# A hybrid decoder step in fp32: transposed triangular inverse by DVE block turns, and the tile order of the in projection

**Profile.** One profiled execution on the slowest core, in us unless ns is written; L12 is line 12 of the kernel. 1 busy time (PEld: TensorE's weight loads), 2 busy tenths in 40 slices (PEclk: granted clock), 3 DMA queues, 4 the chain that ended last, 5 costly groups with the idle time before them and its releaser, 6 DMA issues.

```text
span 2147.2 us, 40561 instructions
## 1 busy us (share of the span) xinstructions
PE 1899.6 (88%) x16248; PEld 1653.0 (77%) x16248; DVE 957.6 (45%) x1777; ACT 703.4 (33%) x1438; POOL 269.1 (13%) x450
## 2 busy tenths in 40 slices
PE   3999797897999999997996968984799999999983
PEld 3777566775999999996774657863689989989772
DVE  3269631524333233324596414322553735718434
ACT  3221342413222132222213423311543634617432
POOL 1028320300000000010085202001000000000001
PEclk9999897798999999998998977896899999999995
DMA  8455320022555355523342200203668869779663
GB/s 308 158 177 178 112 83 13 3 84 98 165 168 175 112 172 163 184 105 114 138 138 74 83 22 3 74 10 117 221 199 276 283 215 332 240 236 322 193 242 132
DMA packets 88028, 328.70 MB, mean 153 GB/s; under 512 B 10595, under 2 KB 11203, under 8 KB 86563
## 3 DMA queue, kind: packets, MB, share of 16 engines
q1 hardware_dynamic: 79778, 295.18, 41.1%
q0 software_dynamic: 5120, 20.43, 2.6%
q10 hardware_dynamic: 2944, 10.49, 1.4%
HBM read 276.59 MB, written 49.46 MB: 152 GB/s over the span
## 4 chain that ended last, share of the span: by engine, by line
PE 78%; POOL 7%; DVE 6%; issue 4%; ACT 2%; DMA 2%; SPq 0%; POOLq 0%; ACTq 0%; DVEq 0%
PE PB L815 10%; PE PB L817 9%; PE PB L816 9%; PE PB L1002 8%; PE PB L1003 7%; PE PB L953 7%; PE PB L950 7%; POOL TMP L2243 4%; PE PB L951 3%; POOL XA L2244 3%; PE PB L690 1%; PE PB L991 1%; PE PB L442 1%; PE PB L706 1%; PE PB L992 1%
## 5 line engine op out<-in xcount | busy, mean ns | idle before, releaser
L1002 PE MATMUL PB<-hT,ring 128*128 128x288 f32 x864 | 289.0, 417 | 18.9 <-ACT hT L1534 18.3
L1003 PE MATMUL PB<-hT,ring 128*128 128x288 f32 x864 | 284.1, 411 | 0.0
L815 PE MATMUL PB<-HH,VH 128*128 128x288 f32 x704 | 209.7, 298 | 17.6 <-DVE HL L1891 15.9
L1002 PEld LDWEIGHTS PB<-hT,ring 128*128 128x128 f32 x864 | 164.9, 194 | 67.0 <-ACT hT L1534 18.8
L950 PE MATMUL PB<-XX,UH 128*128 128x512 f32 (+3 forms) x704 | 213.0, 370 | 1.5 <-DVEq L1983 1.5
L816 PE MATMUL PB<-HL,VH 128*128 128x288 f32 x704 | 208.8, 297 | 0.0
L817 PE MATMUL PB<-HH,VL 128*128 128x288 f32 x704 | 208.0, 295 | 0.0
L1003 PEld LDWEIGHTS PB<-hT,ring 128*128 128x128 f32 x864 | 167.3, 194 | 47.2
L951 PE MATMUL PB<-XX,UL 128*128 128x256 f32 (+3 forms) x704 | 181.6, 258 | 0.0
L815 PEld LDWEIGHTS PB<-HH,VH 128*128 128x128 f32 x704 | 133.0, 189 | 18.2 <-issue 18.2
L950 PEld LDWEIGHTS PB<-XX,UH 128*128 128x128 f32 x704 | 132.1, 188 | 12.8 <-DVEq L1983 1.7
(11 more groups left out here) (482 smaller groups left out, 3646.9 us busy)
## 6 DMA issues: line engine op xcount, KB each, us to landing
SS<-in_w_ada SPq DMA_DIRECT2D x88, 512.0 KB, 5.8
ring<-in_moe_gu SPq DMA_DIRECT2D x88, 512.0 KB, 4.6
RX<-in_moe_gu SPq DMA_DIRECT2D x88, 512.0 KB, 4.6
ring<-in_w_in SPq DMA_DIRECT2D x48, 512.0 KB, 3.5
ring<-in_ffn_gu SPq DMA_DIRECT2D x46, 512.0 KB, 4.3
RX<-in_moe_dn SPq DMA_DIRECT2D x44, 512.0 KB, 4.6
ring<-in_moe_dn SPq DMA_DIRECT2D x44, 512.0 KB, 4.6
moe_in<-CO SPq DMA_DIRECT2D x30, 512.0 KB, 5.5
```

The lines of the kernel that those rows point to most:

```text
L815: pe.matmul(out, a[0], b[0], start=first, stop=False)
L1002: mm(main[:, 0:HN], w, rows(k)[:, 0:HN], start=(k == 0), stop=(k == KD - 1))
L1003: end = mm(rest[:, 0:HN], w, rows(k)[:, HN:T], start=(k == 0), stop=(k == KD - 1))
```

**Timings so far.**

| what | value |
|---|---|
| median of 3 runs | 2149.41 us (2148.02 to 2151.97) |
| profiled execution | 2149.24 us, its span 2147.2 us |
| mean granted TensorE clock | 0.923 of full speed |
| busy in the span: PE, PEld, DVE, ACT, POOL | 1899.6, 1653.0, 957.6, 703.4, 269.1 us |
| records: PE matmuls | 16248 |
| in projection, layer 0 and layer 1 | 54 to 275 us and 977 to 1194 us |
| chunk work of the delta rule with the inverse | 280 to 450 us and 1200 to 1370 us |

**Task.**

```python
proj = h @ p['w_in'][l]
a_val, a_gate, qkv, z, b_raw, a_raw, lru_x, lru_g = jnp.split(proj, ...)
# convolution branch
u = a_val * jax.nn.sigmoid(a_gate)
u, new_conv_a = causal_dwconv(u, s_conv_a, p['conv_a_w'][l])            # 31 taps
y_a = jax.nn.silu(layernorm(u + p['conv_a_b'][l], p['ln_a_g'][l], p['ln_a_b'][l]))
# delta rule branch: chunks, each with the inverse of a unit lower triangular matrix
tinv = lax.linalg.triangular_solve(lower + eye, eye, left_side=True, lower=True, unit_diagonal=True)
# recurrent branch
xc, new_conv_lru = causal_dwconv(lru_x, s_conv_lru, p['conv_lru_w'][l]) # 4 taps
log_a = -LRU_C * r * jax.nn.softplus(-lam)
a = jnp.exp(log_a)
b = jnp.sqrt(-jnp.expm1(2.0 * log_a)) * (i * x)                         # then a scan h = a h + b
y_c = rmsnorm(hs * jax.nn.gelu(lru_g), p['lru_norm'][l])
mix = jnp.concatenate([y_a, y_b, y_c], axis=-1) @ p['w_out'][l]
```

**Change tried.** Two things. **The inverse**: TensorE no longer makes T. It makes the transpose alone, and DVE turns its 32x32 blocks (`dve.transpose`) into T after each subtraction. Level 0 has no product any more. The waits and counts of the semaphore `p_pe` follow (`merge` in place of `inv`). **The in projection**: `TILES` and `PLACE` go, so that tiles run in the order of w_in: A_VAL, A_GATE, LRU_X, LRU_G, q/k/v. The small work behind the tiles moves with them: decay sums from p = 6 to 4, the four gates from p = 2 to 5 to two each at 7 and 8, the recurrent norm from 10 to 12, the layernorm sums from 15 and 16 to 14 and 15, the squares of q and k one place forward. DVE makes the gated input and `conv_a(0)` first, then the recurrent filters, `conv_a(1)` and the recurrence. ACT computes a by an exp with the scale LM[:, l, 0], made once at the start, and the reciprocal with one addition goes. GpSimd begins with the sample filter.

The core of the diff:

```diff
-TILES = tuple(range(LRU_X, QKV)) + tuple(range(LRU_X)) + tuple(range(QKV, M_IN))
-PLACE = {m: p for p, m in enumerate(TILES)}
...
-        t_out = lambda n: PB[BANK_INV[buf(n)]][:, P:3 * P].rearrange("p (a h c) -> p a h c", a=2, h=H)
+        t_out = lambda n: PB[BANK_INV[buf(n)]][:, P:2 * P].rearrange("p (h c) -> p h c", h=H)
...
-            if 2 <= p < 6:
-                c, a = (p - 2) // 2, p % 2
...
+            if p in (7, 8):
+                c = p - 7
+                for a in range(2):
+                    if 2 * c + a == 0:
+                        pe.wait_ge(S["small_ready"], 4 * l + 3)
+                        pe.wait_ge(S["in_small"], 16 * 8 * (l + 1))
+                    else:
+                        pe.wait_ge(S["lru_t"], 8 * l + 2 * c + a)
+                    pe.wait_ge(S["conv_l"], 4 * l + 2 * (c + 1))
+                    mm(PB[5][:, 0:HN], WL[:, a, c, :], XL[:, c, 0:HN], start=True, stop=True)
+                    mm(PB[6][:, 0:HN], WL[:, a, c, :], XL[:, c, HN:T], start=True, stop=True).then_inc(S["lru_g_pe"], 1)
...
-            if p in (15, 16):
+            if p in (14, 15):
...
-                if v == 0:
-                    pe.wait_ge(S["um_ready"], prep(l, n))
-                else:
-                    pe.wait_ge(S["t_done"], inv(l, n, v - 1) + 1)
+                pe.wait_ge(S["t_done"], inv(l, n, v - 1) + 1)
...
-                            mm(t_out(n)[quad(j), 0, hh, :], t[quad(j), 1, hh, :], pc[quad(j), hh, :], start=True, stop=True, tile_position=(j * Q, j * Q))
-                            end = mm(t_out(n)[quad(j), 1, hh, :], pc[quad(j), hh, :], t[quad(j), 1, hh, :], start=True, stop=True, tile_position=(j * Q, j * Q))
+                            end = mm(t_out(n)[quad(j), hh, :], pc[quad(j), hh, :], t[quad(j), 1, hh, :], start=True, stop=True, tile_position=(j * Q, j * Q))
...
-                    for n in members:
-                        power(n, v)
                     if v > 0:
+                        for n in members:
+                            power(n, v)
...
-                act.wait_ge(S["lru_t"], 6 * (l + 1))
+                act.wait_ge(S["lru_t"], 8 * l + 6)
+                for c in range(2):
+                    fn(lru_r[:, c, :], lru_r[:, c, :], ACT.Exp, scale=LM[:, l, 0, c:c + 1], bias=LM[:, l, 0, c:c + 1]).then_inc(S["lru_t"], 1)
                 fn(lru_b, lru_u, ACT.Sqrt).then_inc(S["lru_sqrt"], 1)
...
-            then(dve.tensor_scalar(tr, tz, 1.0, None, ALU.add))
-            then(dve.reciprocal(tr, tr))
+            ae, ti, tz, sq, hs = lru_r, lru_i, lru_u, lru_b, XL
+            then(dve.scalar_tensor_tensor(tz, ae, 1.0, tz, ALU.add, ALU.mult))
+            then(dve.scalar_tensor_tensor(sq, ae, 1.0, sq, ALU.add, ALU.mult))
             then(dve.tensor_scalar(tz, tz, -1.0, 1.0, ALU.mult, ALU.add))
...
             modulation(IN_BATCH[l])
+            conv_q(11)
...
-                dve.tensor_tensor(t[0:m, 1], eye, UM[buf(n)][0:m, 0], ALU.subtract)
-                dve.wait_ge(S["p_pe"], inv(l, n, 0) + 1)
-                dve.tensor_tensor(t[0:m, 0], eye, p_out(n)[0:m], ALU.subtract).then_inc(S["t_done"], 1)
+                then(dve.tensor_tensor(t[0:m, 1], eye, UM[buf(n)][0:m, 0], ALU.subtract))
+                dve.transpose(t[0:m, 0], t[0:m, 1]).then_inc(S["t_done"], 1)
...
-                    dve.tensor_tensor(t, t, t_out(n)[0:m], ALU.subtract).then_inc(S["t_done"], 1)
+                    then(dve.tensor_tensor(t[:, 1], t[:, 1], t_out(n)[0:m], ALU.subtract))
+                    dve.transpose(t[:, 0], t[:, 1]).then_inc(S["t_done"], 1)
...
-                for i in range(2):
-                    next_in(i)
-                    next_out(i)
```

More of the change, by code:

```diff
@@ L604, in power @@
                         for j in range(m // Q):
-                            end = mm(p_out(n)[quad(j), hh, :], UM[b][quad(j), v, hh, :], IDQ[quad(j), :] if v == 0 else TC[b][quad(j), 0, hh, :],
+                            end = mm(p_out(n)[quad(j), hh, :], UM[b][quad(j), v, hh, :], TC[b][quad(j), 0, hh, :],
                                      start=True, stop=True, tile_position=(j * Q, j * Q))
@@ L1129, in beside_act @@
                 fn(ELS[:], ELS[:], ACT.Exp).then_inc(S["small_exp2"], 1)
-            if p == 10:
+            if p == 11:
+                for c in range(2):
+                    act.wait_ge(S["lru_scan"], 2 * l + c + 1)
+                    fn(SQ[:, c, :], XL[:, c, :], ACT.Square).then_inc(S["yc_sq"], 1)
+            if p == 12:
                 act.wait_ge(S["yc_pe"], l + 1)
@@ L1151, in rows @@
                 fn(SQ[:, i, HN:T], PB[6][:, 0:HN], ACT.Copy).then_inc(S["l2_sq"], 1)
-            if p == 15:
+            if p == 13:
                 for i in range(3):
                     silu_of(i)
+            if p == 14:
+                silu_of(3)
+                silu_of(4)
                 for c in range(2):
@@ L1185, in beside_act @@
                 fn(SM[0:TS, 13, 16:20], sums_out[0:TS, 16:20], ACT.Sqrt, bias=EPSC[0:TS, 0:1]).then_inc(S["small_exp2"], 1)
+                silu_of(9)
                 silu_of(10)
+            if p == 19:
                 silu_of(11)
@@ L1665, in mixer_dve @@
                 dve.tensor_tensor(pv_s(hs[:, c, TP:T]), pv_s(hs[:, c, TP:T]), gs, ALU.mult).then_inc(S["lru_scan"], 1)
[L1666 to L1681 removed]
+            for i in range(3):
+                conv_q(i)
             dve.wait_ge(S["yc_sqrt"], 2 * (l + 1))
@@ L1686, in mixer_dve @@
                 dve.scalar_tensor_tensor(XL[:, c, :], hs[:, c, :], par("lru_norm", l, c), RS[:], ALU.mult, ALU.mult).then_inc(S["yc_ready"], 1)
-            conv_a(1)
-            for i in range(4):
+            for i in range(3, 6):
                 conv_q(i)
@@ L1693, in mixer_dve @@
                 dve.scalar_tensor_tensor(XA[:, c, HN:T], PB[6][:, 0:HN], -1.0 / 256, XA[:, c, HN:T], ALU.mult, ALU.add).then_inc(S["ln_sub"], 1)
-            for i in range(4, 8):
+            for i in range(6, 8):
                 conv_q(i)
@@ L1699, in mixer_dve @@
                 dve.tensor_tensor(XA[:, c, :], XA[:, c, :], RS[:], ALU.mult).then_inc(S["ln_done"], 1)
-            for i in range(8, 12):
+            for i in range(8, 11):
                 conv_q(i)
-            dve.wait_ge(S["conv_q"], 24 * (l + 1))
             dve.wait_ge(S["small_exp2"], 6 * (l + 1))
@@ L1764, in next_level @@
                     t = TC[b][0:m]
-                    dve.tensor_tensor(t, t, t_out(n)[0:m], ALU.subtract).then_inc(S["t_done"], 1)
+                    then(dve.tensor_tensor(t[:, 1], t[:, 1], t_out(n)[0:m], ALU.subtract))
+                    dve.transpose(t[:, 0], t[:, 1]).then_inc(S["t_done"], 1)
                 elif v == QLEVELS:
                     dve.wait_ge(S["pad_ready"], 4 * l + 1)
-                    dve.tensor_scalar(T64[b][quad(1), :, 0:Q], t_out(n)[quad(1), 0], -1.0, None, ALU.mult)
-                    for j in (0, 2):
-                        e = dve.tensor_scalar(TF[b][quad(j), :, (j + 1) * Q:(j + 2) * Q], t_out(n)[quad(j), 1], -1.0, None, ALU.mult)
-                    e.then_inc(S["t_done"], 1)
+                    for j in (2, 0):
+                        e = dve.tensor_scalar(TF[b][quad(j), :, (j + 1) * Q:(j + 2) * Q], t_out(n)[quad(j)], -1.0, None, ALU.mult)
+                    then(e)
+                    dve.transpose(T64[b][quad(1), :, 0:Q], TF[b][quad(0), :, Q:2 * Q]).then_inc(S["t_done"], 1)
                 else:
@@ L2171, in _ @@
             then(dve.tensor_scalar(LM[:, :, 5, :], LM[:, :, 5, :], 2.0, None, ALU.mult))
+            then(dve.tensor_scalar(LM[:, :, 0, :], LM[:, :, 5, :], -2.0, None, ALU.mult))
             for a, nm in enumerate(("lru_b_a", "lru_b_i")):
@@ L2275, in _ @@
                 pool.dma_start(io["n_ap"][l], UA[:, :, TP:AO]).then_inc(S["out_states"], 16)
-                for i in range(2, 14):
+                for i in range(14):
                     next_in(i)
```

119 lines of the change are left out of this document (52 added, 67 removed).

**After the run.** Change in run time: -3.6%.

The changed kernel takes 2073.78 us in the median of 4 runs (2071.39 to 2077.18), the kernel before 2150.69 (2148.02 to 2154.41): ratio 0.9642, 95% interval [0.9620, 0.9665]. Run again beside the last experiments it gave 2078.05 and 0.9653 [0.9631, 0.9674]. The forecast was 2072.

The account below looks back on a forecast made before the run. TensorE bounds the kernel, stalled by GpSimd's filter in the in projection and by instruction supply in the inverse. Gains of 33.6 + 43.5 = 77.1 us give 2072 us; own range 2060 to 2085, with rivals 2058 to 2096.

Parts of the forecast that it names:

- The stall: In projection, layernorm sums: TensorE's wait for GpSimd's sample filter, 15.3 and 19.7 us in layers 0 and 1, goes.
- The gates: In projection: the second of two gate products waits for ACT's tanh, 1.1 us twice a layer, loss 2.2.
- The turned sums: In projection: one set moves from behind tile 19, where GpSimd's tail hid it, to ahead of it; loss 1.2 us.
- DVE's queue: In projection: DVE's in-order work meets every hand-over to TensorE with 5 us or more to spare in both layers.
- rival C: In projection: DVE slips past its 5 us slack, TensorE waits 7 to 10 us a layer; 2089, chance 0.17 with E.
- The turn: Inverse: DVE's transpose of 32x32 blocks, 27 a layer, taken as 0.30 us each, 0.82 kept for the range.
- Rival B: Inverse gives half: turns cost 0.82 us, or gaps are latencies and stay; 2093 us, chance 0.21.
- Inverse, sum: Whole inverse, both groups and layers: 8.5 + 9.0 + 11.5 + 14.5 = 43.5 us gained.
- Group 0: Inverse, first group's stretch: 18.2 us in layer 0, gain 11.5; 20.6 us in layer 1, gain 14.5.
- 28 ns a record: Inverse: instruction supply limits TensorE at about 28 ns per weight load or matmul, one ratio in six stretches.
- my estimate by work: Inverse, group 1, levels 1 to 4: 18.75 us busy less 256 records at 15 ns is 14.9 us.
- The microsecond that I added for hand-overs: Inverse, group 1, levels 1 to 4: an us above the larger estimate, 15.3 by supply, making 16.3 us.

Follow-up runs that it names:

- the last experiments: Changed kernel with GpSimd's sample filter held up by 50 copies, 2097.77 us; with second gate products and chunk 0's diagonals moved, 2054.10 us.
- the second profile: The changed kernel profiled a second time, nothing altered; its pieces of in projection and inverse sum to 74.5 us less than before the change.
- two moves of a few lines: Changed kernel with each pair's second gate product inside the next tile, 2066.19 us; plus chunk 0's diagonals ahead of GpSimd's wait for tile 19, 2054.10 us.

**Why the prediction was right, and where its steps were not.**

- **The stall.** Right in all terms. It was 15.3 and 19.7 us, and in its place stand 19.8 and 11.7 us of slack, inside the 10 to 24 and 7 to 20 of the forecast. The filter took 90.8 us, between the 82.8 and 97 that I had bounded it by. Held up, it makes the stall again.
- **The gates.** 1.0 us for the 1.1 forecast, four times. Not foreseen: TensorE, no longer held up, reaches the modulation's weights before they have landed, 1.4 us in layer 0, about the 1.3 us that layer 0 is short of its term, and 3.4 in the second profile.
- **The turned sums**, a term of 1.2 us, show as the longer wait behind tile 19: 0.8 us in layer 0 and 1.0 in layer 1.
- **DVE's queue** (rival C). It stayed ahead everywhere. No wait of TensorE for a short filter, the norm root or the mean is in the list.
- **The turn.** 0.31 us for 0.30. But its size did not matter: twice as many cost nothing that can be measured. Rival B's sum, 0.52 us for each of 36 turns on the chain, had the wrong form: at 0.35 us more each, 54 of them cost nothing.
- **Inverse, sum.** 46.3 us by the pieces for 43.5, and 43.2 by the medians of the kernel with that part alone.
- **Group 0** is the mis-sized term, in both layers. I took 18.2 us for layer 0 and 20.6 for layer 1, because before the change it was 5 us slower there. By the same windows it took 19.6 in each, 1.4 more and 1.0 less. Up to level 5 it had been 28.0 and 32.8 us before; of the 4.8 between them 2.8 were gaps for instructions (8.6 and 11.4 us) and the rest TensorE's own time. The gaps shrank to 2.5 and 2.1 with the records. The two misses have opposite signs, which is luck for the sum.
- **28 ns a record** was right as a number and wrong as one cause. I took the one ratio in six stretches as the mark of one limit. In group 1 it is two. At the full clock TensorE has 2.69 us of work in a level and stands still for the rest; at half the clock nothing stands still, and 137 records take 4.05 us of TensorE's own work, which is 29.6 ns each by coincidence. The estimate of 15 ns a record of work mixed both: 64 records take 0.75 us at the full clock, 12 ns each, and 1.04 to 1.08 at half, 16 to 17. The forecast stood because products taken away shorten both, and because the two limits lie close together in group 1: 16.2 us at half the clock throughout, 15.2 with gaps and a clock of 0.72. That they do is luck; my estimate by work, 14.9 us, mixed the two clocks. The microsecond that I added for hand-overs didn't come as waits for DVE or ACT.
- **The page on fetching** (Trainium skill, Runtime: NRT & Kernel Launch, Instruction fetch mechanics), by which the cost of it is mostly hidden, agrees with the rest of the program, where the changed kernel has 5.4 us of gaps for nothing shown. It doesn't hold in these stretches: such gaps summed to 26 us in L605, L627 and L628 before, 8 after, 21 with small records added, and none in these lines with half the records.

**What to carry to other kernels.**

Count instructions before columns where TensorE runs bursts of small matmuls. Here each of the 1440 records taken away was worth 30 to 32 ns (43.2 to 46.3 us), each of 1024 tiny ones added cost 21 to 25, and the width up to 32 columns hardly counted. Merging two products of 32 columns into one of 64 gained at the full clock alone. A vector step of 0.35 us added in their place was free while supply or a low clock was the limit. When work becomes early, look at once at who is waited for next: here two moves of a few lines, each read off the new list of waits, brought another 20 to 24 us. A ratio that fits many stretches is not yet one cause; cut the stretch by the granted clock first, and lay the gaps beside the instruction queue's packets.

**What the runs showed of the hardware that I had not expected.**

- A gap for nothing shown in a burst of small matmuls ends 1.2 to 1.6 us after a 16 KB packet of the instruction queue has landed, in all 42 cases looked at.
- TensorE can be busy without a break for 34 us and still be at half the clock.
- Filler can be free. Sixteen dense matmuls of 1.1 us or more left the time where it was, and in layer 1 made the stretch shorter, 14.93 us for 16.19 and 15.75, at a granted clock of 0.98 for 0.71 and 0.72.
- At the half clock a burst of 32x32 products takes the same time for 4, 8 and 32 columns: 64 records in 1.01 to 1.04, 1.03 and 1.08 us. 32 records of 64 columns take 1.07.
- GpSimd and DVE slow each other. A DVE step of 0.28 us took 2.77 beside two GpSimd products of 128x512, and GpSimd's filter took 90.8 us beside DVE's long filters and 81.9 when it ran later.
